# First MLP of a two-layer trunk: its shift and scale summed from halves of the columns, and its input made for all tokens at once

**Trace summary.** The page is one execution under the profiler, slowest core; times in us unless marked ns, Lnnn a source line. Parts: engine busy times, 40 slices in busy tenths (PEclk is TensorE's granted clock), DMA queues, the critical chain, the costliest instruction groups (busy, mean ns, idle before and its releaser), DMA issues.

```text
span 943.6 us, 11434 instructions
## 1 busy us (share of the span) xinstructions
PE 923.8 (98%) x4647; PEld 760.5 (81%) x4647; DVE 635.5 (67%) x624; ACT 418.4 (44%) x513; POOL 43.9 (5%) x76
## 2 busy tenths in 40 slices
PE   8889999999999999999999999999999999999997
PEld 6658877888888888889888888898888888888886
DVE  5696299489578866686667545757856964784444
ACT  6554474455246433264222224555634624643422
POOL 3002000010001001000101000000000000000000
PEclk9999999999999999999999999999999999999999
DMA  9999439617834585424656531273871561246201
GB/s 307 316 352 346 160 135 284 250 55 197 288 114 113 163 331 207 129 71 172 210 178 209 196 114 45 82 275 129 231 265 45 156 223 45 90 122 236 89 23 67
DMA packets 89036, 165.63 MB, mean 176 GB/s; under 512 B 4206, under 2 KB 34002, under 8 KB 88984
## 3 DMA queue, kind: packets, MB, share of 16 engines
q1 hardware_dynamic: 83656, 154.20, 47.6%
q0 software_dynamic: 5328, 10.70, 5.5%
HBM read 158.56 MB, written 6.32 MB: 175 GB/s over the span
## 4 chain that ended last, share of the span: by engine, by line
PE 53%; DVE 1%; issue 0%; ACT 0%; DVEq 0%
PE ps L657 18%; PE ps L658 17%; PE ps L659 17%; PE ps L751 1%; DVE y L1552 0%; DVE in_lo L1563 0%; PE ps L686 0%; ACT in_hi L1191 0%; DVE y L1558 0%; DVE xs L1928 0%; DVE y L1515 0%; DVE y L1509 0%; DVEq L136 0%; ACT work L1163 0%; DVE st L1549 0%
## 5 line engine op out<-in xcount | busy, mean ns | idle before, releaser
L657 PE MATMUL ps<-in_hi,w_parts 128*128 128x512 f32 (+1 forms) x784 | 290.0, 370 | 0.9 <-DVE in_lo L1563 0.4
L658 PE MATMUL ps<-in_lo,w_parts 128*128 128x512 f32 (+1 forms) x784 | 288.1, 367 | 0.0
L659 PE MATMUL ps<-in_hi,w_parts 128*128 128x512 f32 (+1 forms) x784 | 288.1, 367 | 0.0
L1389 DVE TENSOR_TENSOR w_parts<-raw,w_parts 128x2048 fp32r<-128x2048 f32 x81 | 185.5, 2291 | 140.2 <-ACT w_parts L1085 140.1
L1085 ACT ACTIVATE w_parts<-raw 128x2048 fp32r<-128x2048 f32 x81 | 154.8, 1911 | 223.7 <-PE ps L659 204.2
L657 PEld LDWEIGHTS ps<-in_hi,w_parts 128*128 128x128 f32 x784 | 147.8, 188 | 29.4 <-issue 3.3
L659 PEld LDWEIGHTS ps<-in_hi,w_parts 128*128 128x128 f32 x784 | 147.8, 188 | 24.4
L658 PEld LDWEIGHTS ps<-in_lo,w_parts 128*128 128x128 f32 x784 | 147.8, 189 | 24.1
L657 PE MATMUL ps<-w_parts,ops_hi 128*128 128x512 f32 x240 | 93.8, 391 | 2.3 <-DVE y L1441 0.9
L658 PE MATMUL ps<-w_parts,ops_hi 128*128 128x512 f32 x240 | 93.4, 389 | 0.0
L657 PE MATMUL ps<-w_parts,mid_hi 128*128 128x512 f32 x192 | 75.0, 391 | 0.0
(11 more groups left out here) (192 smaller groups left out, 1044.8 us busy)
## 6 DMA issues: line engine op xcount, KB each, us to landing
raw<-in_ffn_w_dram SPq DMA_DIRECT2D x58, 1024.0 KB, 5.4
ada_raw<-in_ada_w_dram SPq DMA_DIRECT2D x56, 512.0 KB, 6.2
xs<-in_ffn_w_dram SPq DMA_DIRECT2D x12, 1024.0 KB, 5.6
raw<-in_conv_in_w_dram SPq DMA_DIRECT2D x16, 512.0 KB, 5.2
xs<-in_ffn_w_dram POOLq DMA_DIRECT2D x6, 1024.0 KB, 8.7
raw<-in_ada_w_dram SPq DMA_DIRECT2D x4, 1024.0 KB, 11.0
ada_sum<-in_ada_w_dram SPq DMA_DIRECT2D x4, 1024.0 KB, 12.8
win<-in_ada_w_dram SPq DMA_DIRECT2D x4, 1024.0 KB, 12.1
```

Source lines behind the costliest of these rows:

```text
L657: nc.tensor.matmul(o, hi, b_hi, start=start, stop=False, skip_group_check=on)
L658: nc.tensor.matmul(o, hi, b_lo, start=False, stop=False, skip_group_check=on)
L659: return nc.tensor.matmul(o, lo, b_hi, start=False, stop=stop, skip_group_check=on)
L1389: nc.vector.tensor_tensor(w_lo[:, u % W_SLOTS, :], raw_of(u), w_hi[:, u % W_SLOTS, :].bitcast(F32), ALU.subtract).then_inc(w_lo_ready, 1)
```

**Starting point.**

| what | value |
|---|---|
| median of 3 runs | 944.35 us (943.44 to 946.1) |
| the profiled execution's own time, and its span | 945.35 us, 943.6 us |
| TensorE busy | 923.8 us, 98% of the span |
| VectorE, ScalarE busy | 635.5 us (67%), 418.4 us (44%) |
| granted clock of TensorE, mean | 0.996 |
| transfers | 165.63 MB, mean 176 GB/s |
| eight transposes, the turns of two parts, from 72.97 us | 1.09 us |

**Reference program.**

```python
for i in range(DEPTH):
    sh_m, sc_m, gt_m, sh_f, sc_f, gt_f = jnp.split((silu_c @ ada_w[i] + ada_b[i])[:, None, :], 6, axis=-1)
    h = modulate(rms_norm(x, norm_g[i, 0]), sh_m, sc_m)
    y = pool_mixer(h, ...) if kind == KIND_POOL else short_conv_mixer(h, ...)
    x = x + gt_m * rms_norm(y, norm_g[i, 1])
    hf = modulate(rms_norm(x, norm_g[i, 2]), sh_f, sc_f)
    x = x + gt_f * rms_norm(sqrelu_mlp(hf, ffn_w1[i], ffn_w2[i]), norm_g[i, 3])

def modulate(h, shift, scale):
    return h * (1.0 + scale) + shift

def sqrelu_mlp(h, w1, w2):
    return jnp.square(jax.nn.relu(h @ w1)) @ w2
```

**Change tried.** The last eight blocks of `PRE` are no longer 256 columns of shift or scale, but 512 columns of shift and scale together for a quarter of the rows, in two transfers of 2 KB rows. So four blocks make one half of both (`late_columns(h)`, four chunks of features), and `copy_late` and `turn_late` carry the sums there. The input of the MLP is made chunk by chunk for all 512 tokens (`first_input(n)`). The first unit is multiplied by whole chunks behind the first half, and the blocks of the second half are summed between them. All turned tokens are copied by ScalarE first. VectorE makes the residual and norm of the fourth tile ahead of the columns.

```diff
--- before.py
+++ after.py
@@ -86,10 +86,10 @@
 SHIFT_M, SCALE_M, GATE_M, SHIFT_F, SCALE_F, GATE_F = range(6)
 
 PRE = ([(s, c) for c in range(4) for s in (SCALE_M, SHIFT_M)] + [(GATE_M, c) for c in range(4)]
-       + [(s, c) for c in range(4) for s in (SCALE_F, SHIFT_F)])
+       + [(h, kk) for h in range(2) for kk in range(UK)])
 PRE_GATE, PRE_F = 8, 12
 
-SUMS = [(2 * c, 2 * c + 1) for c in range(4)] + [(PRE_GATE + c,) for c in range(4)] + [(PRE_F + 2 * c, PRE_F + 2 * c + 1) for c in range(4)]
+SUMS = [(2 * c, 2 * c + 1) for c in range(4)] + [(PRE_GATE + c,) for c in range(4)] + [tuple(PRE_F + UK * h + kk for kk in range(UK)) for h in range(2)]
 
 
 PRE_SLOTS = (4, 5, 0, 1, 2, 3, 6, 0, 1, 2, 3, 6, 7, 8, 1, 2, 3, 7, 8, 2)
...
@@ -280,10 +283,10 @@
                     ada_sum[:, :, :].rearrange("p a d -> p (a d)"), mod_rows[:, :, :].rearrange("p a d -> p (a d)"),
                     y[:, 0:2 * D], y[:, 2 * D:4 * D], raw[:, 0, :],
                     win[:, 0:4, :].rearrange("p a t -> p (a t)"), win[:, 4:8, :].rearrange("p a t -> p (a t)"))[PRE_SLOTS[i]]
-            return slot.rearrange("p (k n) -> p k n", k=NC)
+            return slot.rearrange("p (k s n) -> p k s n", k=2, s=2) if i >= PRE_F else slot.rearrange("p (k n) -> p k n", k=NC)
 
         def pre_value(i):
-            return 16 * PRE_SLOTS[:i + 1].count(PRE_SLOTS[i])
+            return sum(32 if b >= PRE_F else 16 for b in range(i + 1) if PRE_SLOTS[b] == PRE_SLOTS[i])
 
         def sums_of(i):
             return next(n for n, pair in enumerate(SUMS) if i in pair)
...
@@ -534,7 +534,14 @@
 
                     sp.wait_ge(d_lo, NC)
                 seg, part = PRE[i]
-                sp.dma_start(pre_slot(i), ada_rows(0)[:, :, seg * D + part * Q:seg * D + (part + 1) * Q]).then_inc(pre_in[PRE_SLOTS[i]], 16)
+                if i >= PRE_F:
+
+                    h, kk = PRE[i]
+                    rows = ada_rows(0)[:, 2 * kk:2 * kk + 2, SHIFT_F * D:(SCALE_F + 1) * D].rearrange("p k (s n) -> p k s n", s=2)
+                    for s in range(2):
+                        sp.dma_start(pre_slot(i)[:, :, s, :], rows[:, :, s, half(h)]).then_inc(pre_in[PRE_SLOTS[i]], 16)
+                else:
+                    sp.dma_start(pre_slot(i), ada_rows(0)[:, :, seg * D + part * Q:seg * D + (part + 1) * Q]).then_inc(pre_in[PRE_SLOTS[i]], 16)
 
             def load_ada(i):
                 if i < ADA_SLOTS:
@@ -855,6 +862,12 @@
                         pe.wait_ge(gate_sums, n - 2 - 4 + 1)
                     else:
                         pe.wait_ge(cols_read, cols_value(n - 2))
+                if i >= PRE_F:
+                    for j in range(4):
+                        mm = nc.tensor.matmul(ps[32 * j:32 * (j + 1), sums_bank(n), :], silu_wide[:, 1, 2 * PRE[i][1] + j % 2, :], pre_slot(i)[:, j % 2, j // 2, :],
+                                              start=first, stop=last)
+                    mm.then_inc(ada_done, 1)
+                    return
                 for k in range(NC):
                     j = k % 4
                     mm = nc.tensor.matmul(ps[32 * j:32 * (j + 1), sums_bank(n), 0:Q], silu_wide[:, i - SUMS[n][0], k, :], pre_slot(i)[:, k, :],
@@ -922,17 +935,20 @@
                                    w_hi[:, 0, n * Q:(n + 1) * Q], w_lo[:, 0, n * Q:(n + 1) * Q], kk == 0, kk == 1)
                 mm.then_inc(pool_done, 1)
 
-            def turn_first(side, pair):
+            def turn_late(h):
+
+                pe.wait_ge(late_picks, 1)
+                pe.wait_ge(ada_row, cols_value(8 + h))
+                for j in range(4):
+                    mm = nc.tensor.matmul(ps[:, sums_bank(8 + h), 2 * j:2 * j + 2], late_row[:, h, j * P:(j + 1) * P], pick_late[:, :], start=True, stop=True)
+                mm.then_inc(ada_turned, 1)
+
+            def turn_first(i):
+                side, pair = FIRST_TURNED[i]
                 pe.wait_ge(x1_norm, 2 * side + 2)
                 pe.wait_ge(y0_gated, GROUPS)
-                if FIRST_BANK[side, pair] == 6:
-                    i = FIRST_MADE.index((side, pair))
-                    wait_pos(pe, f_made, i)
-                elif pair == 1:
-                    pe.wait_ge(xt_copied, len(FIRST_COPIED))
-                else:
-                    wait_pos(pe, xt_copied, FIRST_COPIED.index((side, pair)))
-                o = first_turn(side, pair)
+                wait_pos(pe, xt_copied, i - 1)
+                o = first_turn(i)
                 for n in range(2):
                     for t in range(2):
                         tr = nc.tensor.transpose(o[:, n, toks(t)], y_tok[:, 2 * side + t, (2 * pair + n) * P:(2 * pair + n + 1) * P], ident[:, :])
@@ -940,67 +956,46 @@
 
             def start_pairs():
 
-
-                def part(side, pair):
-
-                    pe.wait_ge(f_lo, FIRST_MADE.index((side, pair)) + 1)
-                    need_weights(1)
-                    for k in (2 * pair, 2 * pair + 1):
-                        for m in range(4):
-                            last = feat_products(1, k, m, 0, k, COLS, toks(2 * side, 2), k == 0 and side == 0, False)
+                def chunk(u, k):
+                    pe.wait_ge(f_lo, k + 1)
+                    for m in range(4):
+                        last = feat_products(u, k, m, u - 1, k, COLS, ALL, k == 0, False)
                     return last
 
-                def third_unit(pair):
-
-                    pe.wait_ge(f_lo, FIRST_MADE.index(pair) + 1)
-                    for k in (2 * pair - UK, 2 * pair - UK + 1):
-                        for m in range(4):
-                            last = feat_products(3, k, m, 0, UK + k, COLS, ALL, False, k == UK - 1)
-                            if k == UK - 1:
-                                last.then_inc(bank_done, 1)
-
                 def second_unit(m):
-                    need_weights(2)
                     for k in range(UK):
                         last = feat_products(2, k, m, 1, k, COLS, ALL, k == 0, False)
                     return last
 
-                turn_first(0, 0)
-                add_up(PRE_F + 2)
-                turn_first(0, 2)
-                add_up(PRE_F + 3)
-                part(0, 0)
+                need_weights(1)
+                chunk(1, 0)
+                turn_first(4)
+                turn_first(5)
+                chunk(1, 1)
                 add_up(PRE_F + 4)
-                turn_first(1, 0)
-                turn_first(0, 3)
+                turn_first(6)
+                turn_first(7)
+                chunk(1, 2)
                 add_up(PRE_F + 5)
-                turn_up(9)
-                turn_first(1, 2)
-                turn_up(10)
-                turn_first(0, 1)
-                part(1, 0)
-                turn_first(1, 3)
+                chunk(1, 3).then_inc(unit_done, 1)
+                need_weights(2)
+                pe.wait_ge(xt_copied, len(FIRST_TURNED))
                 add_up(PRE_F + 6)
-                turn_first(1, 1)
-                part(0, 1)
+                second_unit(2)
                 add_up(PRE_F + 7)
-
-                pe.wait_ge(f_lo, 4)
-                second_unit(2)
-                turn_up(11)
                 second_unit(3)
-                part(1, 1).then_inc(unit_done, 1)
-                pe.wait_ge(cols_read, cols_value(len(SUMS) - 1))
+                turn_late(1)
                 second_unit(0)
-                need_weights(3)
-                third_unit(2)
+                pe.wait_ge(cols_read, cols_value(9))
                 second_unit(1).then_inc(unit_done, 1)
-                third_unit(3)
-                need_weights(4)
-                for m in range(4):
-                    for k in range(UK):
-                        last = feat_products(4, k, m, 1, UK + k, COLS, ALL, False, k == UK - 1)
-                    last.then_inc(bank_done, 1)
+                for u in (3, 4):
+                    need_weights(u)
+                    for m in range(4):
+                        for k in range(UK):
+                            if m == 0:
+                                pe.wait_ge(f_lo, UK + k + 1)
+                            last = feat_products(u, k, m, u - 3, UK + k, COLS, ALL, False, k == UK - 1)
+                        last.then_inc(bank_done, 1)
 
 
             pe.wait_ge(ones_ready, 1)
@@ -1051,10 +1046,18 @@
             turn_up(6)
             turn_up(7)
             add_up(PRE_F)
+            stay_busy(0, 6)
             add_up(PRE_F + 1)
             stay_busy(0, 6)
-            turn_up(8)
-
+            turn_first(0)
+            turn_first(1)
+            add_up(PRE_F + 2)
+            stay_busy(0, 6)
+            add_up(PRE_F + 3)
+            turn_first(2)
+            turn_first(3)
+            turn_late(0)
+            stay_busy(0, 6)
 
             ffn(0)
 
@@ -1297,14 +1300,18 @@
                 act.wait_ge(x1_sq, t + 1)
                 nc.scalar.activation(st0[:, 6, t:t + 1], st0[:, 5, t:t + 1], ACT.Sqrt, bias=eps[:, 0:1], scale=1.0 / D).then_inc(x1_rms, 1)
 
```

(137 more changed lines are left out.)

**Estimate beforehand.** It took TensorE to bound the kernel from the first MLP's products to the end: 6.4 us for the later start less 3.0 us of work given back, 3.4 us slower, 947.6 us, range 944.6 to 951.2.

**After the run.** Run time went up by 0.91%.

The median rose from 944.42 us (943.44 to 946.1) to 952.76 us (951.79 to 955.38), 8.3 us. The ratio is 1.0091, with a 95% interval of 1.0066 to 1.0115: slower by 0.9%.

The account below looks back on a forecast made before the run.

Parts of the forecast that it names:

- The step that failed: From the first MLP's first products (68.91 us) to the end, TensorE is nearly packed and sets the time.
- A later start goes into the end whole: First MLP: each microsecond of later start or added work on TensorE goes into the end whole.
- The start itself: First MLP's first products move from 68.91 to 75.3 us, 6.4 us later, as each chunk waits for all 512 tokens.
- the wait for the fourth token tile: Tile ready at 68.8 us, turn of the sums about 71.4, then about 3.3 us to the first products: 74.7.
- TensorE's own order of turns, sums and idle matmuls: Before the first products, this order may hold the start to 75.9 us.
- The work given back: First MLP: about 1.5 us from turns ahead of the start and 1.5 us from whole-width products, 3.0 us together.
- The turns and column turns that lie ahead of the start: Two of each leave the 4.85 us stretch between the first two parts, other half likewise thinner: about 1.5 us saved.
- The whole-width products of the first unit: Unit one: should save about 1.5 us, each product's fixed part being paid half as often.
- The larger rows: Bring shift and scale earlier, sums not waited for last; opposite case: transfers pace the stretch, 942 us, faster 0.1.
- The clock: A clock staying low, as the 0.66 granted in the stretch before, would add a microsecond or two.

Follow-up runs that it names:

- the version by sides: On top of the early split, first four chunks made and multiplied in halves of 256 tokens, second side's turns behind the first inputs: 949.51 us, ratio 1.0052.

**Why the prediction had the direction right and the size wrong.**

The change made the kernel slower by 8.3 us, and the forecast was 3.4 us slower, 947.6 us with a range up to 951.2.

**The main cause, which the forecast lacked.** The third unit's weights were split too late. ScalarE and VectorE run their work in the order of the program, and the change put the copy of the second half's sums and the last four chunks of the input ahead of that split. The sums of the second half come late, as TensorE makes them between the products of the first and the second unit: ScalarE waited 11.02 us for them with the weights unsplit, split the third unit from 102.90 us instead of 84.83, and TensorE stood for 3.3 us and then ran eight products at the low clock, 1.7 us more. With the split moved ahead of the sums in both engines (the early split, below), and TensorE's order untouched, the kernel took 947.23 us instead of 952.76; the ratio to the kernel before fell from 1.0091 to 1.0042, 4.6 us by the ratios and 5.5 us by the medians.

**The step that failed.** The forecast said that TensorE sets the time from the first product to the end, because it was packed there before, and looked for what the change did to the start and to the work. It put the wait for the third unit's weights at nothing. It didn't follow the order of ScalarE and VectorE through the third unit, though the diff moves both splits to the end of their lists. The wait and the clock behind it measured 5.2 us.

Without this step the forecast's total is near: 947.6 us, and 947.23 with the early split. That it is so near is in part luck. The forecast had 6.4 us for the start less 3.0 us of work given back. The profiles have 6.8 us, less 1.8 us given back in this stretch, less 1.2 us that was won back only behind the four units, which the forecast didn't have: 3.8 us.

**A later start goes into the end whole: right.** In the kernel before, with the third and fourth tile alone moved ahead of the first inputs, the first products started 2.07 us later and the four units ended 3.47 us later, of which 1.4 us was the clock behind the pause; the kernel took 949.14 us against 944.18.

**The start itself: the size near, the reason half right.** The forecast put it at 75.3 us, and it was 74.28. The whole stretch began 1.4 us earlier in the changed kernel's profile, because before's profile happened to have a lower clock at 35 to 45 us, where the same 24 products took 4.56 us against 3.07. Counted from the first residual sum, the products started 9.3 us behind it before and 16.1 us in the changed kernel, 6.8 us later, where the forecast had 6.4. It took a point between two ways: the wait for the fourth token tile (74.7 us) and TensorE's own order of turns, sums and idle matmuls (75.9 us). With the 1.4 us added, the start was 75.7, so the second way is the one that the trace shows. The fourth tile was ready at 67.29 us, and TensorE came to its turns at 68.20 without a pause; what was waited for last was the copy of the sums and the column turn. With the early split and the sums, their copy and their turn moved ahead, the products started 2.3 us earlier (71.43 for 73.71), and the kernel took 946.04 us, a ratio of 1.0017. What the wait for all four tiles would cost by itself wasn't isolated: a version that needs only two tiles was again held by its sums, and by 1.6 us of low clock ahead of them (products at 74.25 us).

**The work given back: oversized, by the products.** The forecast had 3.0 us. From the first product to the end of the four units, the early-split version took 51.2 us against 53.0 before, 1.8 us. The turns and column turns that lie ahead of the start now gave 1.7 us, where the forecast had 1.5. The whole-width products of the first unit gave 0.3 us (48 in 11.6 us, where 96 of half the width took 11.95), where it had 1.5, and the other products took 0.2 us more. Starts were 0.227 us apart at full width and 0.12 at half, so a product of half the width costs little over half.

**The larger rows: the transfers off the path, as forecast, but not the sums.** The transfers moved 387 GB/s instead of 348, so those that the change made larger do run faster. With 1 KB rows again, on top of the early split, the kernel had a ratio of 1.0041 to the kernel before, against 1.0042 with 2 KB rows. The Trainium skill, "Perfetto Trace Analysis", section "DMA Optimizations", says that small transfers, under 2 KB, carry much overhead each and larger ones use the memory's bandwidth better. Here a whole transfer shrank, from 1 MB to 512 KB, and only its rows grew, from 1 KB to 2 KB; read for the rows, the rates agree, by 11%. The kernel's time doesn't follow: TensorE waited for the first two blocks, 0.57 and 0.41 us with 1 KB rows, and then that much less for the second tile, and it waited for neither the third nor the fourth block. But the forecast also said that the sums wouldn't be what is waited for last, and they were: by their place in TensorE's and ScalarE's order, not by their transfers.

**The clock: named, but not where it came.** The forecast named a low clock, worth a microsecond or two, outside its sum. In the changed kernel's profile it came behind the wait for the third unit: starts 0.43 us apart where they are 0.227 us apart otherwise, a factor of 1.9, the 1.2 GHz level against 2.4. In the runs with 1 KB rows and with the sums first it came at the first products (0.54 and 0.79 granted), and cost 2.4 us of one profile and 0.3 us of the other. The Trainium skill, "TensorE: Matmul & The Clock Gate", Part 1, says that the gate passes either half or all of the clock's pulses, by how busy TensorE has been. The products' distances agree with the two levels.

**What to carry to other kernels.**

When a change moves one piece of work up or down an engine's list, read the whole list behind it: a wait near its front holds everything after it, also work for a later stage whose data has long arrived. Follow each later `need` of the busiest engine (here the third unit's weights) to the instruction that fills it, and ask what now stands ahead of it. And price a pause of TensorE at more than its length: behind pauses of 2.8 and 3.3 us it lost another 1.4 and 1.7 us to the clock here.

**What was not expected of the hardware.**

The clock around pauses of like length differed from run to run. With the early split TensorE waited 1.3 us and then 1.2 us on its way to the first products, and the granted clock stayed at 1.00. With 1 KB rows it waited 1.3 and 1.1 us, with the same idle matmuls between, and the clock was at 0.54 in the window from 75 to 80 us. It didn't fall in a wait: it went from 1.00 to 0.50 between 72.5 and 73.0 us, when TensorE had been busy with the column turn and the idle matmuls since 70.52. In the version by sides it fell likewise between 64.5 and 65.0 us, amid the sums, after a wait of 1.96 us that had ended at 63.36. What decides between the two wasn't found. The loss, 2.4 us of a profile, is as large as what some of the runs were to tell apart, so here the traces' own distances carried more than the medians.
